# Splitting the head norm of a two-layer hybrid decoder trunk in two, and spreading weight rounding over the attention heads

**Profiler page.** How to read it: one execution, slowest core, us unless ns; L and a number is a source line. 1 busy time by engine, 2 the same in 40 slices (tenths; PEclk the granted TensorE clock), 3 DMA queues, 4 the chain that set the end, 5 groups by cost and what they waited for, 6 DMA issues and landing times. The chain is left out here.

```text
span 2859.2 us, 36159 instructions
## 1 busy us (share of the span) xinstructions
PE 2417.9 (85%) x12114; PEld 2054.6 (72%) x12115; DVE 1661.1 (58%) x1864; ACT 1218.4 (43%) x1638; POOL 279.7 (10%) x283
## 2 busy tenths in 40 slices
PE   4878689999968786859898969977999996989892
PEld 4667568777756675648686869976999885868681
DVE  5544656644375446549797945543333334979795
ACT  2234422222131255337686744432222223868682
POOL 1130018500002300010000000000000000000004
PEclk9988889999989898879999989987999997999996
DMA  7646114432126401059898956652333324989893
GB/s 283 217 125 246 43 59 148 154 95 88 59 90 206 121 30 59 30 200 375 300 377 313 370 190 195 195 171 61 100 106 104 102 88 145 373 300 376 293 378 127
DMA packets 231571, 521.34 MB, mean 182 GB/s; under 512 B 18060, under 2 KB 43762, under 8 KB 231408
## 3 DMA queue, kind: packets, MB, share of 16 engines
q1 hardware_dynamic: 211248, 448.47, 45.7%
q0 software_dynamic: 18496, 64.80, 7.1%
q10 hardware_dynamic: 1664, 6.29, 0.6%
HBM read 488.05 MB, written 29.36 MB: 181 GB/s over the span
## 5 line engine op out<-in xcount | busy, mean ns | idle before, releaser
L191 DVE TENSOR_TENSOR WL<-RAW,WH 128x1024 fp32r<-128x1024 f32 (+1 forms) x802 | 993.2, 1262 | 582.2 <-ACT WH L185 552.7
L185 ACT CAST WH<-RAW 128x1024 fp32r<-128x1024 f32 (+1 forms) x802 | 826.3, 1051 | 811.1 <-PE PS L1028 273.8
L873 PE MATMUL PS<-WH,HTH 128*128 128x512 f32 x672 | 272.1, 405 | 61.2 <-DVE WL L191 42.6
L1028 PE MATMUL PS<-HTH,WH 128*128 128x224 f32 (+1 forms) x896 | 290.9, 325 | 14.1 <-DVE HTL L224 6.2
L1028 PE MATMUL PS<-HTH,WL 128*128 128x224 f32 (+1 forms) x896 | 289.7, 323 | 0.0
L1028 PE MATMUL PS<-HTL,WH 128*128 128x224 f32 (+1 forms) x896 | 289.5, 323 | 0.0
L873 PE MATMUL PS<-WH,HTL 128*128 128x512 f32 x672 | 267.3, 398 | 0.0
L873 PE MATMUL PS<-WL,HTH 128*128 128x512 f32 x672 | 267.2, 398 | 0.0
L873 PEld LDWEIGHTS PS<-WH,HTH 128*128 128x128 f32 x672 | 129.7, 193 | 90.4 <-DVE WL L191 46.8
L1028 PEld LDWEIGHTS PS<-HTH,WH 128*128 128x128 f32 x896 | 172.4, 192 | 24.6 <-issue 17.0
L1028 PEld LDWEIGHTS PS<-HTH,WL 128*128 128x128 f32 x896 | 172.5, 193 | 7.5
(11 more groups left out here) (276 smaller groups left out, 4248.6 us busy)
## 6 DMA issues: line engine op xcount, KB each, us to landing
RAW<-in_exp_w_gate SPq DMA_DIRECT2D x224, 512.0 KB, 5.3
RAW<-in_exp_w_up SPq DMA_DIRECT2D x224, 512.0 KB, 5.2
RAW<-in_exp_w_down SPq DMA_DIRECT2D x224, 512.0 KB, 5.0
MODW<-in_w_mod POOLq DMA_DIRECT2D x80, 512.0 KB, 4.2
RAW<-in_w_in SPq DMA_DIRECT2D x32, 512.0 KB, 5.1
expert_rows<-ZERO SPq DMA_DIRECT2D x4, 4096.0 KB, 28.1
RAW<-in_ffn_w_gate SPq DMA_DIRECT2D x22, 512.0 KB, 3.9
RAW<-in_ffn_w_up SPq DMA_DIRECT2D x22, 512.0 KB, 3.8
```

What stands on the lines that cost most here:

```text
L185: eng.copy(WH[s][:, 0:n], RAW[s][:, 0:n]).then_inc(rounded, 1)
L191: eng.tensor_tensor(WL[s][:, 0:n], RAW[s][:, 0:n], WH[s][:, 0:n].bitcast(fp32), SUB).then_inc(split, 1)
L873: ins = eng.matmul(PS[:, w, :], xt[:, k, 0:P], wt[s][:, kk * 512:(kk + 1) * 512], start=(k == 0 and j == 0), stop=(k == DC - 1 and j == 2))
L1028: ins = eng.matmul(o, wt[s][:, f:f + P], xt[:, k, 0:N], start=(k == 0 and j == 0 and (not small or fc % 2 == 0)), stop=(k == DC - 1 and j ...
```

**Starting point.**

| | us |
|---|---|
| median of 3 runs | 2861.69 |
| lowest, highest | 2854.57, 2865.99 |
| the profiled execution: its own time | 2860.84 |
| its span | 2859.2 |

**Task.**

```python
def _hybrid_mixer(h, ...):
    z = h @ w_in                       # (512, 1024) @ (1024, 2470), fp32
    (fq, fk, fv, f_logit, b_gate, c_gate, h_in, c_q, c_kv, k_rope) = split(z)
    cum_log_f = cumsum(log_sigmoid(f_logit + b_f))
    o_fox = _block_causal_attention(fq, fk, fv, cum_log_f)     # 6 heads of 64
    o_conv = b_gate * _causal_depthwise_conv(c_gate * h_in, w_conv)   # 4 heads of 64
    q = (_rms_norm(c_q, q_g) @ w_uq)                           # 6 heads of 64 + 32 (rope)
    kv = (_rms_norm(c_kv, kv_g) @ w_ukv)
    ...
    o_mla = _block_causal_attention(q, k, v)                   # 6 heads of 64
    o = concatenate([o_fox, o_conv, o_mla])                    # 16 heads of 64
    o = _rms_norm(o per head, head_g)
    return o @ w_o                                             # (512, 1024) @ (1024, 1024)

def reference(...):
    for layer in range(2):
        h = x * (1 + scale1) + shift1
        x = _layer_norm(ALPHA * x + (1 + gate1) * _hybrid_mixer(h, ...), ...)
        h = x * (1 + scale2) + shift2
        # dense SwiGLU (2816) in layer 0, top-2-of-8 expert SwiGLU (3584) in layer 1
        x = _layer_norm(ALPHA * x + (1 + gate2) * y, ...)
    return x
```

**Modification.**

- The head norm is done in two parts of eight heads. Part 0 (the six heads of group 0 and two of the convolution's) is squared, summed and scaled between the two groups; part 1 (the other two of the convolution's and the six of group 1) behind group 1.
- The output projection takes the heads of part 0 first. Their transposes stand ahead of the last P.V product of the last head; those of part 1 stand behind the first two weight units, and each unit waits for its own two chunks of HTL instead of all eight. The rows of `w_o` are now loaded in the order of the heads, and its second half of columns is computed first.
- The 4 units in front of group 0 and the 6 in front of group 1 are no longer rounded in one go; one unit follows each head, on ScalarE and on VectorE, whose loops over heads are written out.
- The first operation of the layer norm behind the projection is two of 512 columns instead of one of 1024.

```diff
-O_CHUNKS = [slice(0, 2), slice(2, 6, 3), slice(6, 8), slice(3, 5)]
-O_ORDER = [0, 1, 2, 5, 6, 7, 3, 4]
+O_PAIR = [0, 1, 2, 6, 7, 3, 4, 5]
...
+        def heads_square(eng, l, part):
+
+            eng.wait_ge(A["oev"], ATT(l, part) + HEADS)
+            eng.wait_ge(conv_done, l + 1)
+            dst, h0, c0 = (CN, 0, 12) if part == 0 else (OSQ, 6, 14)
+            for i in range(TC):
+                eng.activation(dst[:, i, 0:384], OA[:, i, h0:h0 + 6, :].rearrange("p h d -> p (h d)"), ACT.Square)
+                eng.activation(dst[:, i, 384:512], OA[:, i, c0:c0 + 2, :].rearrange("p h d -> p (h d)"),
+                               ACT.Square).then_inc(osq, 1)
+
+        def heads_sqrt(eng, l, part):
+            q = 2 * l + part
+            sums = SS[:, 1, :].rearrange("p (i h) -> p i h", h=16)[:, :, 8 * part:8 * part + 8]
+            eng.wait_ge(on_sum, 4 * (q + 1))
+            eng.activation(sums, sums, ACT.Sqrt, bias=CST[:, C_EPS + 1:C_EPS + 2], scale=1.0 / HD).then_inc(on_sqrt, 1)
+
+        def heads_sum(eng, l, part):
+            q = 2 * l + part
+            src = CN if part == 0 else OSQ
+            for i in range(TC):
+                eng.wait_ge(osq, 4 * q + i + 1)
+                eng.tensor_reduce(SS[:, 1, 16 * i + 8 * part:16 * i + 8 * part + 8],
+                                  src[:, i, 0:512].rearrange("p (h d) -> p h d", d=HD), AX.X, ADD).then_inc(on_sum, 1)
+
+        def heads_norm(eng, l, part):
+            q = 2 * l + part
+            h0, c0 = (0, 12) if part == 0 else (6, 14)
+            rs = SS[:, 1, :].rearrange("p (i h) -> p i h", h=16)[:, :, 8 * part:8 * part + 8]
+            eng.wait_ge(on_sqrt, q + 1)
+            eng.reciprocal(rs, rs).then_inc(on_rd, 1)
+            eng.wait_ge(on_rd, q + 1)
+            for i in range(TC):
+                for h, o, n in ((h0, 0, 6), (c0, 6, 2)):
+                    ins = eng.tensor_tensor(OA[:, i, h:h + n, :], OA[:, i, h:h + n, :],
+                                            SS[:, 1, 16 * i + 8 * part + o:16 * i + 8 * part + o + n].unsqueeze(2)
+                                            .to_broadcast([P, n, HD]), MUL)
+                ins.then_inc(on_done, 1)
+
...
-        def att_pe(eng, l, g):
+        def att_pe(eng, l, g, close=lambda: None):
             K, b = (HD + 2, KQ_MLA)[g], ATT(l, g)
...
                 if not last:
                     att_score(eng, hb + 1, 2, 1 - p, K)
                     att_score(eng, hb + 1, 3, 1 - p, K)
+                if last:
+                    close()
                 att_pv(eng, hb, h, 3, p, w)
...
-        def att_act(eng, l, g):
+        def att_act(eng, l, g, between=lambda h: None):
             K, b = (HD + 2, KQ_MLA)[g], ATT(l, g)
...
                 pev(hb, 3)
 
             qev(b, 0)
-            head(b, 0, first=True)
-            with eng.Fori(0, 2) as it:
-                head(b + 1 + 2 * it, 1)
-                head(b + 2 + 2 * it, 0)
-            head(b + 5, 1, last=True)
-
-        def att_dve(eng, l, g):
+            for h in range(HEADS):
+                head(b + h, h % 2, last=h == HEADS - 1, first=h == 0)
+                between(h)
+
+        def att_dve(eng, l, g, between=lambda h: None, close=lambda: None):
             K, b = (HD + 2, KQ_MLA)[g], ATT(l, g)
...
@@ -601,11 +638,10 @@
                     kev(hb + 1, 1 - p)
 
             kev(b, 0)
-            head(b, 0, 0, first=True)
-            with eng.Fori(0, 2) as it:
-                head(b + 1 + 2 * it, 1 + 2 * it, 1)
-                head(b + 2 + 2 * it, 2 + 2 * it, 0)
-            head(b + 5, 5, 1, last=True)
+            for h in range(HEADS):
+                head(b + h, h, h % 2, last=h == HEADS - 1, first=h == 0)
+                between(h)
+            close()
             take(b + 5, 5, 1)
...
-                eng.tensor_tensor(LT[i % 2][:, :].rearrange("p (a b) -> p a b", a=2), src(i),
-                                  GB[:, n % 2, :].rearrange("p (a b) -> p a b", a=2), MUL).then_inc(ln_bn, 1)
+                for at, part in src(i):
+                    ins = eng.tensor_tensor(LT[i % 2][:, at], part, GB[:, n % 2, at], MUL)
+                ins.then_inc(ln_bn, 1)
...
-                for half in range(2):
+                for half in (1, 0):
                     for u in range(4):
-                        if l == 0 and half == 1 and u == 2:
...
-                        load(sp, b + 24 + 4 * half + u, 0, w_o[l, :, O_CHUNKS[u], half * 512:(half + 1) * 512], 2, 512)
+                        load(sp, b + 28 - 4 * half + u, 0, w_o[l, :, 2 * u:2 * u + 2, half * 512:(half + 1) * 512], 2, 512)
...
                 for k in range(4):
                     g = VCOL[:, (0, 4)[k // 2] + 2 * l + k % 2:(0, 4)[k // 2] + 2 * l + k % 2 + 1]
                     te_scale(act, TE["c", l] + k, 0, 4 + k, T, g)
-                for j in range(4):
-                    round_unit(act, b + 20 + j, 0, 2 * UP_COLS[j])
-                att_act(act, l, 0)
+                att_act(act, l, 0, lambda h: round_unit(act, b + 20 + h, 0, 2 * UP_COLS[h]) if h < 4 else None)
+                heads_square(act, l, 0)
+                heads_sqrt(act, l, 0)
...
-                for n in range(24, 30):
-                    round_unit(act, b + n, 0)
-                att_act(act, l, 1)
-
-                act.wait_ge(A["oev"], ATT(l, 1) + HEADS)
-                act.wait_ge(conv_done, l + 1)
-                for i in range(TC):
-                    act.activation(OSQ[:, i, :], OA[:, i, :, :].rearrange("p h d -> p (h d)"), ACT.Square).then_inc(osq, 1)
-                act.wait_ge(on_sum, 4 * (l + 1))
-                act.activation(SS[:, 1, :], SS[:, 1, :], ACT.Sqrt, bias=CST[:, C_EPS + 1:C_EPS + 2],
-                               scale=1.0 / HD).then_inc(on_sqrt, 1)
-                for k in range(DC):
-                    g = VCOL[:, 8 + 8 * l + O_ORDER[k]:8 + 8 * l + O_ORDER[k] + 1]
-                    te_scale(act, TE["o", l] + k, 0, k, T, g)
+                att_act(act, l, 1, lambda h: round_unit(act, b + 24 + h, 0))
+
+                def scale_heads(ks):
+                    for k in ks:
+                        te_scale(act, TE["o", l] + k, 0, k % 4, T, VCOL[:, 8 + 8 * l + k:8 + 8 * l + k + 1])
+                scale_heads(range(2))
+                heads_square(act, l, 1)
+                scale_heads(range(2, 4))
+                heads_sqrt(act, l, 1)
+                scale_heads(range(4, 8))
                 for n in range(30, 32):
                     round_unit(act, b + n, 0)
...
                 for k in range(4):
                     te_split(dv, TE["c", l] + k, 0, k, T)
-                for j in range(4):
-                    rest_unit(dv, b + 20 + j, 0, 2 * UP_COLS[j])
-                att_dve(dv, l, 0)
+                att_dve(dv, l, 0, lambda h: rest_unit(dv, b + 20 + h, 0, 2 * UP_COLS[h]) if h < 4 else None)
+                heads_sum(dv, l, 0)
+                heads_norm(dv, l, 0)
...
                 dv.wait_ge(A["staged"], ATT(l, 1))
                 dv.tensor_copy(KA[:, :, :, 64:96], KRO[:, :, :].unsqueeze(1).to_broadcast([P, HEADS, TC, ROPE])).then_inc(rope_done, 1)
-                for n in range(24, 30):
-                    rest_unit(dv, b + n, 0)
-                att_dve(dv, l, 1)
-                for i in range(TC):
-                    dv.wait_ge(osq, 4 * l + i + 1)
-                    dv.tensor_reduce(SS[:, 1, 16 * i:16 * i + 16], OSQ[:, i, :].rearrange("p (h d) -> p h d", d=HD),
-                                     AX.X, ADD).then_inc(on_sum, 1)
-                dv.wait_ge(on_sqrt, l + 1)
-                dv.reciprocal(SS[:, 1, :], SS[:, 1, :]).then_inc(on_rd, 1)
-                dv.wait_ge(on_rd, l + 1)
-                for i in range(TC):
-                    dv.tensor_tensor(OA[:, i, :, :], OA[:, i, :, :],
-                                     SS[:, 1, 16 * i:16 * i + 16].unsqueeze(2).to_broadcast([P, 16, HD]), MUL).then_inc(on_done, 1)
-                for k in range(DC):
-                    te_split(dv, TE["o", l] + k, 0, k, T)
+
+                def split_heads(ks):
+                    for k in ks:
+                        te_split(dv, TE["o", l] + k, 0, k, T)
+                att_dve(dv, l, 1, lambda h: rest_unit(dv, b + 24 + h, 0))
+                split_heads(range(2))
+                heads_sum(dv, l, 1)
+                split_heads(range(2, 4))
+                heads_norm(dv, l, 1)
+                split_heads(range(4, 8))
                 for n in range(30, 32):
                     rest_unit(dv, b + n, 0)
                 if l == 0:
                     dv.memset(ACC[:, :, :], 0.0).then_inc(dve_acc, 1)
                 norm_cols(dv, 2 * l)
-                ln_dve(dv, 2 * l, lambda i: PS[:, i::4, :], lambda i: dv.wait_ge(wo_done, 4 * l + i + 1))
+                ln_dve(dv, 2 * l, lambda i: ((slice(512, D), PS[:, 4 + i, :]), (slice(0, 512), PS[:, i, :])), lambda i: dv.wait_ge(wo_done, 4 * l + i + 1))
...
-                att_pe(pe, l, 1)
+
+                def heads_turn(ks):
```

(35 more changed lines are left out.)

**Effect.** The edit cost 0.8% of the run time.

| | before | after |
|---|---|---|
| median us | 2861.38 | 2883.67 (4 runs, 2883.48 to 2883.87) |
| ratio, 95% interval | 1 | 1.008 [1.006, 1.010] |
| span of the profiled execution, us | 2859.2 | 2881.9 |
| mean granted TensorE clock | 0.918 | 0.908 |

The kernel became 0.8% slower. "Between" is from the last output of group 0 to the first QT copy of group 1; the tail is from the last output of group 1 to the layer norm.

The account below looks back on a forecast made before the run. It took chains of engines waiting for each other in both mixers as the bound: 19 us saved less 13.5 us ring cost, 5.5 us a layer, 11 in two, or 2851 us (likeliest 2852); range 2838 to 2872.

Parts of the forecast that it names:

- The tails: From group 1's last output to the layer norm, both layers: TensorE's waits and transposes shrink, 13 us off each tail.
- the delay of the last head: In the tail: early heads' transposes delay the last head by about 2.5 us, their splits another 2.
- The norm of part 0: Between the groups of heads: it hides behind the up projections, so no cost was counted.
- Rounding no longer ahead of the groups: Fronts of the groups: VectorE takes the keys sooner, 5 us off ahead of group 1, 1 us ahead of group 0.
- The ring: Heads of attention: cast and rest become links through ScalarE and VectorE, costing 13.5 us a layer.
- slack in TensorE's queue: Within the heads: absorbs part of cast (1.0 us) and rest (1.26 us), leaving 1.9 us a head in group 1.
- the 4 of the forecast: Heads of group 0: ring cost of 4 us for its four units.
- The half clock: Within the heads: emptier TensorE falls to half clock; told only within the slower case, slower given 0.13.
- the strongest way to the other side: Heads: full 2.3 us ring cost plus waits, and half clock, some 28 us a layer, near 2880 us; slower 0.13.
- its 27.0 us: Both layers' heads: the forecast's ring cost, given as 13.5 us a layer.
- 38 were forecast: Both layers' mixers: savings of tails and earlier group fronts, given as 19 us a layer.

**Why the prediction was wrong.**

The main cause of the slowdown: with one weight unit behind each head, VectorE's rest of a unit waited for a cast that stood behind the whole of ScalarE's head, and the next head's first maximum, exp and transposes waited for that rest in turn. This ring made a head 9.6 us instead of 7.2 at full clock, and with the idle time in it TensorE's clock fell to half, where a head takes 12.3 us. With VectorE's rest moved one head later and nothing else changed, the two mixers were 64.0 us shorter. Of these, 24.2 us went away too when TensorE's idle time was filled with transposes that nobody reads, so that the clock stayed up (2864.5 us); what remains, 39.9 us, is the ring at full clock. With the rest one head later the kernel took 2822.1 us, against 2883.7 as changed (with 2861.4 for the kernel before beside it) and 2857.2 for the kernel before beside itself.

Point by point:

- **The tails (forecast: 13 us off each, the delay of the last head counted in).** Right in kind and a little low. With the units rounded ahead as before and the rest of the change in place, the tails fell from 59.6 and 58.2 us to 42.6, and group 1 grew by 1.0 us: 16.0 and 14.6 us off. The kernel then took 2828.8 us, 1.05% less than before [0.78%, 1.32%].
- **The norm of part 0 (forecast: hidden behind the up projections).** Right: the stretch between the groups was 24.0 us with it and without it.
- **Rounding no longer ahead of the groups (forecast: 5 us off ahead of group 1, 1 us ahead of group 0).** Between the kernel with the units ahead and the one with the rest a head later, the stretch between the groups fell from 24.0 to 20.3 us and group 1 by 1.9 and 1.7 us: 5.6 and 5.4 us. Ahead of group 0 next to nothing came off: from ScalarE's last copy of the input projection to its first copy to QT it took 14.95 us in every kernel, and VectorE's first copy to KT came 1.74 us behind that instead of 1.82.
- **The ring (forecast: 13.5 us a layer, 1.9 us a head of group 1).** This is the step that failed. Its mechanism was named as it turned out, but the term was too small by more than half: it missed 37.0 us in the two layers, 24.2 us of them the half clock, which stood in the sum at nothing, and 12.8 us the ring. Between the changed kernel and the one with the rest a head later the mixers differ by 194.0 - 164.8 = 29.2 us and 195.4 - 160.5 = 34.8 us (in layer 0 the second head ran at half clock even without the ring, about 4.7 us that are missing from that difference).
  - At full clock the ring costs 2.4 us a head and not 1.9. The estimate took it that slack in TensorE's queue would absorb part of the 2.3 us of cast and rest. Instead the ring had one more link: the first product with V waits for the output of the head before, which VectorE writes only after four masks and maxima, and TensorE stood idle 1.44 us for it. One turn read from the rows is 5.0 us from the rest through the maxima and OA to that product, 3.1 us on to ScalarE's last copy, 0.5 us of copy and 1.1 us of cast: 9.6 us. That OA is a link is read from the trace; no run took it away. With TensorE's idle time filled, so that the clock stays up, the mixers were still 17.8 and 22.1 us longer than with the rest a head later; that has about a microsecond of the filling itself in the tail. The heads behind the four units of group 0 took 9.5, 8.6, 9.65 and 8.7 us against 7.1, about 8 us together and not the 4 of the forecast.
  - The half clock was left out of the sum and told only as the strongest way to the other side, with some 28 us a layer for ring and clock together and a time near 2880 us. It happened: filling the idle time took 11.4 and 12.8 us off the mixers of the changed kernel. In the two heads ahead of the drop in layer 1's group 1 no wait of TensorE was longer than 1.45 us, but two of about 1.0 and 1.4 us came in each head; before the change none there was longer than 0.4 us.

Put into the forecast's sum in place of its 27.0 us, the ring at full clock (39.9 us with the filling in it) gives a time near 2864 us, inside the stated range, as is the 2864.5 us that the kernel with the filling took; ring and clock together (64.0 us) give 2888 us. All the savings came to 42.8 us in the mixers where 38 were forecast, which brings that to 2883 us. It was the fall of the clock that carried the time out of the range.

The Trainium skill, page "TensorE: Matmul & The Clock Gate", section "A second HAM failure mode: psum-queue depth-cycling", tells of a kernel in which "the PE micro-idles between MM groups frequently enough that HAM oscillates" (HAM is its name for the unit that gates TensorE's clock by its activity). This trace agrees: the granted clock goes from 1.00 to 0.50 and back within a group of six heads, with waits of 1.45 us at most in the two heads before the fall. The same page, section "What's actually happening", says that "activity releases the throttle"; the filled kernel shows it from the other side, with a granted clock of 1.00 behind the first head of each group, in heads that are as long as the ring makes them.

**What to carry to other kernels.**

Work that is put into the gaps of two engines that hand work to each other must not make one wait for the end of the other's turn: look at which of them ends its turn last (in the kernel before ScalarE, by 2.1 us) and let the consumer take what the producer made one turn earlier. When a dependent pair of operations closes such a ring, price it as the whole of both (here 2.3 us of work cost 2.4 us a head) and not less some slack, follow the ring through every in-order operation up to the next hand-over, and ask what the granted clock does when the busiest engine gets gaps. A change of several parts is to be judged by part: here one gained 28 us and the other lost 50 on the same kernel.

**What the runs showed of the hardware.**

- Idle time in short pieces was enough here for TensorE's clock to fall to half: heads of 9.6 us with TensorE busy 7.1 us and no wait above 1.45 us were followed by stretches at 0.50, where the same head took 12.3 us. Heads of 7.2 us with TensorE busy 6.7 us and no wait above 0.4 us were not. With identity transposes in those waits (busy 9.0 of 9.5 us) the clock stayed at 1.00.
- With the loops over heads written out on ScalarE and VectorE a head took 7.12 us instead of 7.25, with the same work in it. The rows point to VectorE's loop: its output OA used to start 0.33 us behind the start of the reciprocal ahead of it and TensorE waited 0.38 us for it; written out, with fixed addresses, it is 0.20 and 0.26 us. No run took the two loops apart.
- Whether group 0's second head runs at half clock varies, and not with the change alone. Counted from the group's first copy to QT the clock rose to 1.00 after 10.7 to 11.6 us or after 22.2 to 22.5 us. It was the later time in layer 0 of the kernel before, of the one with the units ahead and of the one with the rest a head later, and in layer 1 of the changed kernel; then that head took 12.3 us between its copies to QT. The earlier time was that of the filled kernel in both layers (8.8 us). Why it is one or the other stays open.
